# Four first loads in halves on two queues, and two q transposes one unit later, in a hybrid decoder layer

**Profiler page.** How to read it: one execution, slowest core, us unless ns; L and a number is a source line. 1 busy time by engine, 2 the same in 40 slices (tenths; PEclk the granted TensorE clock), 3 DMA queues, 4 the chain that set the end, 5 groups by cost and what they waited for, 6 DMA issues and landing times.

```text
span 300.8 us, 4379 instructions; the slowest of 8 cores (298.7 to 300.8 us)
## 1 busy us (share of the span) xinstructions
PE 289.6 (96%) x1657; PEld 253.0 (84%) x1657; DVE 229.1 (76%) x391; ACT 174.8 (58%) x293; POOL 4.8 (2%) x20
## 2 busy tenths in 40 slices
PE   4899999999999999999999999999999999999992
PEld 2779988879999999999999988888888888888881
DVE  1587747997989598989798989999995548646615
ACT  2568536546486768686666676955975443533420
POOL 1100000000000000000000000000000000000001
PEclk9799999999999999999999999999999999999998
DMA  6997662564545433334444444344468564453003
GB/s 119 303 325 270 252 200 89 163 248 150 223 158 170 139 142 139 143 139 160 147 169 169 167 157 156 142 139 145 161 255 270 169 249 150 143 212 135 0 0 141
DMA packets 8516, 51.22 MB, mean 170 GB/s; under 512 B 1328, under 2 KB 1456, under 8 KB 2864
## 3 DMA queue, kind: packets, MB, share of 16 engines
q1 hardware_dynamic: 8352, 50.95, 49.0%
q10 hardware_dynamic: 144, 0.00, 0.0%
HBM read 49.90 MB, written 1.05 MB: 169 GB/s over the span
## 4 chain that ended last, share of the span: by engine, by line
PE 85%; DVE 7%; DMA 4%; ACT 1%; issue 1%; DVEq 0%; SPq 0%; POOLq 0%; POOL 0%; ACTq 0%
PE ring_ps L348 27%; PE ring_ps L339 22%; PE ring_ps L325 15%; PE side_ps L348 7%; DMA w_raw<-weights 4%; PE ring_ps L425 3%; PE side_ps L457 3%; PE side_ps L482 2%; DVE w_lo L812 2%; PE side_ps L468 2%; DVE att L809 1%; DVE qu L812 1%; DVE kk L812 1%; PE ring_ps L391 1%; PE side_ps L382 1%
## 5 line engine op out<-in xcount | busy, mean ns | idle before, releaser
L606 ACT ACTIVATE w_hi<-w_raw 128x1024 fp32r<-128x1024 f32 x90 | 93.8, 1055 | 63.6 <-PE ring_ps L348 35.1
L812 DVE TENSOR_TENSOR w_lo<-w_raw,w_hi 128x1024 fp32r<-128x1024 f32 x90 | 108.8, 1221 | 19.0 <-ACT w_hi L606 18.3
L339 PE MATMUL ring_ps<-h_both,w_hi 128*128 128x512 f32 x192 | 69.3, 398 | 0.0
L348 PE MATMUL ring_ps<-w_hi,h_both 128*128 128x512 f32 x176 | 55.8, 392 | 0.0
L339 PE MATMUL ring_ps<-h_both,w_lo 128*128 128x256 f32 x192 | 49.8, 280 | 0.0
L325 PE MATMUL ring_ps<-h_both,w_hi 128*128 128x258 f32 x256 | 46.1, 281 | 0.0
L339 PEld LDWEIGHTS ring_ps<-h_both,w_hi 128*128 128x128 f32 x192 | 35.8, 188 | 6.5
L325 PEld LDWEIGHTS ring_ps<-h_both,w_hi 128*128 128x128 f32 x256 | 39.3, 188 | 0.3
L348 PEld LDWEIGHTS ring_ps<-w_hi,h_both 128*128 128x128 f32 x176 | 33.0, 188 | 6.8
L339 PEld LDWEIGHTS ring_ps<-h_both,w_lo 128*128 128x128 f32 x192 | 36.3, 189 | 1.3
L325 PE MATMUL ring_ps<-h_both,w_lo 128*128 128x258 f32 x128 | 36.1, 282 | 0.0
(11 more groups left out here) (122 smaller groups left out, 400.0 us busy)
## 6 DMA issues: line engine op xcount, KB each, us to landing
w_raw<-weights SPq DMA_DIRECT2D x44, 1024.0 KB, 5.1
x_rows<-x SPq DMA_DIRECT2D x2, 512.0 KB, 8.4
w_raw<-weights SPq DMA_DIRECT2D x2, 512.0 KB, 10.5
out<-zc SPq DMA_DIRECT2D x4, 256.0 KB, 2.1
zc<-x SPq DMA_DIRECT2D x1, 512.0 KB, 14.0
prob<-g_post SPq DMA_DIRECT2D x1, 512.0 KB, 7.0
mask<-masks SPq DMA_DIRECT2D x1, 384.0 KB, 9.2
rope<-tables SPq DMA_DIRECT2D x1, 192.0 KB, 6.6
```

The source lines that it names most:

```text
L339: ins = nc.tensor.matmul(dst, w, moving, start=kt == 0 and n == 0, stop=kt == KT - 1 and n == 1)
L348: ins = nc.tensor.matmul(dst, left[:, kt, cols], w[:, a, :], start=kt == 0 and n == 0, stop=kt == KT - 1 and n == 2)
L606: return nc.scalar.activation(dst, src, ACT.Copy)
L812: return nc.vector.tensor_tensor(dst, a, b, ALU.subtract)
```

**Timings so far.**

| what | before |
|---|---|
| median of 3 runs | 303.02 us (302.08 to 303.85) |
| profiled execution, its own time | 302.54 us |
| span of its slowest core (5); of all cores | 300.8 us; 298.7 to 300.8 us |
| TensorE matmul busy | 289.6 us (96%) |
| VectorE, ScalarE busy | 229.1 us (76%), 174.8 us (58%) |
| mean granted TensorE clock of that core | 0.990 |
| loads | 51.22 MB, mean 170 GB/s |

**Computes.**

```python
h = rmsnorm(x, g_pre)
proj = jnp.einsum('btd,de->bte', h, w_in)
xc, bg, cg, zc, q, k, v, za, ga, gb = jnp.split(proj, SPLIT_IDX, axis=-1)
ua = jax.nn.silu(zc) * short_gated_conv(xc, bg, cg, w_conv)     # B * causal conv3(C * x)
ya = jnp.einsum('btc,cd->btd', ua, w_proj_conv)
q, k = rope(q, positions), rope(k, positions)                   # 16 query heads, 2 kv heads of 64
ub = jax.nn.silu(za) * sliding_window_attention(q, k, v, sinks) # window 128
yb = jnp.einsum('bta,ad->btd', ub, w_proj_attn)
merged = jax.nn.sigmoid(ga) * ya + jax.nn.sigmoid(gb) * yb
y = jnp.einsum('btd,de->bte', merged, w_out)
return x + rmsnorm(y, g_post)                                   # all float32, D_MODEL 1024
```

**Change tried.** The four first loads are each cut into a left and a right half of their columns. SyncE's queue loads the left halves in the old order; ScalarE's queue loads the right half of the first rows, then g_pre, then the other three right halves. Who waits for such a load waits for both halves. The third and the fourth q transpose, and the splits of their results, come one unit later.

```diff
+Q_TURNS = [Q + 7, Q + 9, Q + 12, Q + 14]
...
+        def load_x_half(engine, t, half):
+            cols = slice(half * HALF, (half + 1) * HALF)
+            engine.dma_start(input_rows(t)[:, cols], x[t * P:(t + 1) * P, cols]).then_inc(x_loaded[t], 16)
+
+        def load_unit_half(engine, unit, half):
+            cols, first = slice(half * HALF, (half + 1) * HALF), unit * COLS + half * HALF
+            engine.dma_start(w_raw[:, 0, unit, cols], weights[PAIRS[0], :, first:first + HALF])\
+                .then_inc(first_loaded[unit], 16)
...
-            for unit in range(2):
-                load_x(TILE_ORDER[unit])
-                sp.dma_start(w_raw[:, 0, unit, :], weights[PAIRS[0], :, unit * COLS:(unit + 1) * COLS])\
-                    .then_inc(first_loaded[unit], 16)
+            load_x_half(sp, TILE_ORDER[0], 0)
+            load_unit_half(sp, 0, 0)
+            load_x_half(sp, TILE_ORDER[1], 0)
+            load_unit_half(sp, 1, 0)
...
-                if s in (0, 2):
-                    transpose_q(1 + s // 2)
+                if s in (0, 3):
+                    transpose_q(1 + s // 3)
...
-                if unit == CONV:
+                if unit == CONV + 1:
                     transpose_q(3)
...
-                    act.wait_ge(first_loaded[unit], 16)
+                    act.wait_ge(first_loaded[unit], 2 * 16)
...
-                act.wait_ge(x_loaded[t], 16)
+                act.wait_ge(x_loaded[t], 2 * 16 if t > 0 else 16)
...
+            load_x_half(act, TILE_ORDER[0], 1)
             act.dma_start(gpre_cols[:, :], g_pre).then_inc(gpre_loaded, 16)
+            load_unit_half(act, 0, 1)
+            load_x_half(act, TILE_ORDER[1], 1)
+            load_unit_half(act, 1, 1)
...
-                if now in (Q + 7, Q + 9, Q + 11, Q + 13):
-                    q_hi((now - Q - 7) // 2)
+                if now in Q_TURNS:
+                    q_hi(Q_TURNS.index(now))
...
-                if now in (Q + 7, Q + 9, Q + 11, Q + 13):
-                    q_lo((now - Q - 7) // 2)
+                if now in Q_TURNS:
+                    q_lo(Q_TURNS.index(now))
```

**After the run.** New time over old: 1.0184, so slower.

| what | before | after |
|---|---|---|
| median | 302.55 us (301.67 to 303.85, 4 runs) | 308.06 us (307.4 to 308.59, 4 runs) |
| ratio | | 1.0184, 95% interval 1.0158 to 1.0209 |
| spans of the cores | 298.7 to 300.8 us, median 299.35 us | 303.1 to 306.5 us, median 303.95 us |
| TensorE matmul busy on the slowest core | 289.6 us | 292.1 us |

The change makes the kernel slower by 1.8%, 5.5 us.

The account below looks back on a forecast made before the run. TensorE, busy for 96% of the span, was taken as the bound, so only its gaps could shrink. With 0 us at the start and 0.2 us at the q transposes, 303.0 - 0.2 = 302.8 us, range 301.3 to 304.5 us.

Parts of the forecast that it names:

- g_pre, not the rows, ends the first wait: At the start: g_pre, widened at 6.74 us, lets normalising begin at 9.12 us, although the rows were in by 6.55 us.
- g_pre alternates with its neighbour on the other queue: First loads: g_pre took 5.9 us although 4 KB, because its packets seem to alternate with those of the first rows.
- I take the two as nearly cancelling: 0 us at the start: At the start: g_pre's delay behind 256 KB of rows and the speed-up from two queues nearly cancel, 0 us.
- The loss: At the start: g_pre waits behind 256 KB of rows, 1.1 us at 240 GB/s or 2.3 us at about 110.
- The slow stretch: Transfers from 5.6 to 9.6 us, at about 110 GB/s, where two queues may keep the transfer engines fuller.
- The gain: At the start: two queues may keep the transfer engines fuller, so rows and g_pre come 0.5 to 1 us sooner.
- The way to the other side: At the start: g_pre lands 2 us later, pushing squares and second weights back; 304.7 us, slower by over 0.5% given 0.20.
- The q transposes: Third q transpose: its 0.2 us wait for VectorE goes when it comes one unit later; nothing behind needs it sooner.

**Why the prediction was wrong.**

It said 302.8 us and no change that counts; the kernel took 308.06 us. The main cause is the place of g_pre: 4 KB that the first normalisation needs now stand behind half of the first rows in ScalarE's queue, beside half of the first weights, and land with these, 3.3 us later than before by the medians of the cores. With the first rows loaded whole and g_pre beside them, and everything else of the change kept, the kernel took 302.74 us, just as the kernel before did. With only the first rows in halves and g_pre behind their right half, all other loads as before, it took 306.70 us. So this one step gives back the whole loss when undone, and by itself makes 4.0 of the 5.5 us. Moving g_pre alone isn't enough: issued ahead of the right half of the first rows in the same queue, it was in by 4.0 to 6.2 us, but that half came at 7.3 to 9.6 us, and the four cores that were read took 301.7 to 306.9 us, beside 298.7 to 299.6 us of the same cores before. The rows' second half and g_pre can't both stand first in ScalarE's queue, and the normalisation needs both.

**That g_pre, not the rows, ends the first wait: right after the change, half right before it.** Before, the two paths were about level: on four cores the normalising waited last for the transposes of g_pre, as on the slowest core, from which the prediction was read, and on four for a value that comes from the rows. After, it waited for the transposes on all eight. On core 0 the rows came 0.41 us later and g_pre 4.23 us later; the k/v units began 4.90 us later and the span grew by 4.8 us. Nothing behind hides it: from the k/v units to the end TensorE takes the same 274 us.

**That g_pre alternates with its neighbour on the other queue: right.** Wherever it stood in ScalarE's queue, it landed 0.2 to 1.0 us behind the transfer of the same place in SyncE's queue, whatever that was: on core 0, 0.2 us after 512 KB of rows before the change, after half of unit 0 with it, and after the whole unit 0 where that was its neighbour. The Trainium skill says in "DMA: Bandwidth & Descriptors", section "Queues, rings and completion order", that each transfer engine takes turns between the queues packet by packet; the trace agrees that they take turns, with 4 KB issued at 1.22 us that take 7.8 us beside 256 KB that take 7.7 us.

**The step that failed: "I take the two as nearly cancelling: 0 us at the start".** Both terms were mis-sized. The loss was put at 1.1 to 2.3 us, the time of 256 KB at 240 or 110 GB/s. By the medians of the cores g_pre came 3.3 us later (5.2 to 8.5 us), on core 0 4.2 us. The rate was not the error, the bytes were: between the landing of the first rows and that of g_pre core 0 moved 0.66 MB at a mean of 165 GB/s, two and a half times the 256 KB, because the loads behind moved along. The slow stretch didn't shrink either: on core 0 it lies at 4.4 to 7.2 us in both kernels, at 72 to 143 GB/s before and 10 to 108 GB/s after. The gain, rows and g_pre 0.5 to 1 us sooner by fuller engines, didn't come: the first rows were whole at 4.3 to 6.2 us on the eight cores, against 4.3 to 6.5 us before. It was an assumption that no row carried. The Trainium skill says in "DMA: Bandwidth & Descriptors", section "Rules for kernel authors", that spreading transfers over issuing engines doesn't help the bandwidth, because they share the same transfer engines; the trace agrees, since with three of the four loads in halves unit 1 was in at 11.2 to 14.7 us against 11.7 to 14.2 us.

**The way to the other side, 304.7 us, had the right mechanism and too small a size.** It took 2 us for g_pre (302.8 and 2 make 304.8 us) and had nothing else in it. A late g_pre alone, with the weights in time, cost 4.0 us. What it missed besides is the second delay: behind g_pre, ScalarE's queue runs one turn late. Each right half then lands with the *next* transfer of SyncE's queue, and the last, that of unit 1, with a pair of 1 MB: on all eight cores it lands 0.2 to 1.7 us behind pair 1, at 15.5 to 17.8 us, where the whole unit was in by 11.7 to 14.2 us before. On four of the cores g_pre's own delay hides it but for 0.43 us at most. On three of the others ScalarE waits 1.4 to 1.6 us for it. On the slowest, core 2, ScalarE waits 2.36 us, TensorE 2.89 us for ScalarE, and TensorE then runs for a while at the lower of its two clocks, 1.2 GHz. Stretch 20 to 25 us of core 2, before and after (busy us and instructions of PE, PEld, DVE, ACT, POOL, then the granted clock, share and GB/s of the transfers):

```profile
20.00:25.00 5.00, 5.00 (x25) 4.18 (x24) 3.90 (x5) 3.70 (x6) 0.74 (x2) 1.00 1.00 320
```

```profile
20.00:25.00 5.00, 5.00 (x15) 3.61 (x14) 3.01 (x5) 2.49 (x3) 0.00 (x0) 0.51 0.56 187
```

In this stretch TensorE shows a granted clock of 0.51 and gets through 15 matmuls in place of 25. Core 2 starts the k/v units at 32.37 us, the median core at 29.7 us. The two kernels with a late g_pre and timely weights (g_pre through GpSimd's queue; only the first rows in halves) took 306.64 and 306.70 us, the changed one 308.06 us (1.0134, 1.0131 and 1.0184 of the kernel before); the 1.4 us between them fit this second delay, but no run isolates it.

**The q transposes: right, and too small to measure.** The wait of 0.2 us went; alone the later turns gave a ratio of 1.0001 (0.9979 to 1.0023).

**What to carry to other kernels.**

Ask of every small load which transfer stands at the same place in the other queue: here it landed with that one, small as it was, so put it beside something that is needed no later than itself. A small load in one of two queues here also moved everything behind it by a whole turn against the other queue; pair the lists entry by entry before splitting loads over two queues. And when a sum sets a loss read from rows against a gain that no row shows, let the loss stand.

**What the runs showed of the hardware that was not expected.**

- Two queues took turns by transfers rather than by bytes: after the change, on core 0 the pairs land as (left rows, right rows), (left unit 0, g_pre), (left second rows, right unit 0), (left unit 1, right second rows), (pair 1, right unit 1), at 5.1 and 4.6, 8.9 and 9.0, 10.0 and 10.5, 11.4 and 12.5, 15.0 and 15.7 us, though g_pre has 4 KB and pair 1 1,024 KB. What fits this is the count of packets, which doesn't go by bytes: on core 0, in ScalarE's queue, g_pre alone before (4 KB) is 144 packets, and with only the first rows in halves 256 KB of rows and g_pre together are 288 (packets, MB, share of the transfer engines):

```profile
q10 hardware_dynamic: 144, 0.00, 1.3%
```

```profile
q10 hardware_dynamic: 288, 0.27, 6.7%
```

- A third queue didn't get around this: g_pre issued by GpSimd half a microsecond behind the first rows landed 7.6 us later on core 0, with the halves of unit 0 (6.0 and 7.4 us). A third queue with g_pre issued ahead of the first rows wasn't run.
- The eight transposes of 128x128 that spread g_pre took 1.06 us on core 0 before and 1.94 us after, with a granted clock of 1.00 in both stretches. It isn't the longer idle time ahead of them: with the first rows whole they took 1.94 us after 0.66 us of idling. On cores 2 and 5 of the changed kernel they took the same 1.94 us at a granted clock of 0.50, the lower level. What makes them slower at a shown clock of 1.00 stays open.
